# One low split in eight moved from VectorE to GpSimd, and TensorE's high products put ahead of its wait for the low part

## The chip, the cores and the metric

The kernel runs on the 8 cores of one Trainium2 chip, each with its own TensorE, VectorE, ScalarE, GpSimd, SyncE and DMA engines. The cores work without any exchange: each owns 64 of the 512 tokens and repeats what it needs of the tokens before. The metric is device time in microseconds (us) of the slowest core.

## The reference, cut to what matters

The reference is one decoder layer: three groups of heads, an output projection, and a gated MLP with a short convolution. The change lies in what follows the heads, all in float32:

```
x = x + einsum('bsm,md->bsd', mix, w_out[l])             # 2048 x 2048
h = rmsnorm(x, norm2_g[l])
u = causal_dwconv(einsum('bsd,df->bsf', h, ffn_up[l]), ffn_conv[l])   # 2048 x 11264, width 3
u_gate, u_val = split(u, 2, axis=-1)
x = x + einsum('bsf,fd->bsd', silu(u_gate) * u_val, ffn_down[l])      # 5632 x 2048
return rmsnorm(x, final_g)
```

## The kernel before, in words

A product of two float32 matrices is taken in three products of a rounded type: each operand is split into a high part (its value rounded to fp32r) and a low part (the rest), and high x high, low x high and high x low are summed in PSUM. For the weights the split is made on the core: ScalarE copies the raw weights into `far_hi` (L1712, `far_high`), and VectorE subtracts, `far_lo` = raw - `far_hi` (L1718, `far_low`).

All weights of this stage come as 148 units of 1 MB (128 x 2048 floats), in the order in which they are used. SyncE loads them (L407, `load_far`) into 12 slots of `ffn_raw`. A slot may be loaded again when VectorE has made the low parts of both halves of the unit in it (semaphore `far_lo_done`). A unit has two halves of 128 x 1024, numbered q = 0 to 295. The split parts lie in rings of 6 halves (`FRING`); ScalarE may overwrite a place when TensorE has used the half six before it (`far_used`).

The stage has 30 blocks of 512 output columns:

- the output projection: 4 blocks of 8 halves (q = 0 to 31)
- the up-projection: 22 blocks of 8 halves (q = 32 to 207)
- the down-projection: 4 blocks of 22 halves (q = 208 to 295).

In a half (`half(b, hh)`) TensorE waits until the low part is there, and takes its products in the order of the two 512-column quarters: in the first two projections three for each (activation high x weight high, high x low, low x high; L1654), in the down-projection two (L1661).

Between the halves the engines also do the work on the block before, at places that are fixed by hand. With hh the number of the half in its block, TensorE turns the finished block at hh = 2 (`TURN_AT`), ScalarE takes the sums of the block before out of PSUM at hh = 3 (`TAKE_AT`), and both VectorE and ScalarE have their `late` work at hh = 6 (`WORK_AT`), right behind the split of half 6. For a block of the up-projection that is the convolution on VectorE (three multiplies by the taps, L1828, and two sums, L1834 and L1835) and, on ScalarE, SiLU (L1761) after every first block of a pair; after every second VectorE also multiplies the two halves of the gate (L1841), ScalarE rounds the product (L1764) and VectorE takes its low part (L1844). ScalarE waits for the convolution before it goes on to the high part of half 7, and VectorE needs that for the low part of half 7. So one round of the up-projection is, on VectorE: low part of half 7, low parts of halves 0 to 6 of the next block, convolution, and a short wait for ScalarE.

GpSimd has nothing to do in this stage. In the heads it adds a mask to ten tiles of a bias table (L1148), a TENSOR_TENSOR with both inputs in SBUF.

The code that the change touches:

Of the kernel before, what the change touches and what calls it, by code (L numbers as in the profile page):

```python
# [21 lines left out]
ALU = mybir.AluOpType  # L22
# [41 lines left out]
OWN_STEPS = UNIT // PAIR  # L64
FHALF = 2 * QW
FRING = 6

TAKE_AT, TURN_AT, WORK_AT = 3, 2, 6

# [114 lines left out]
def program(nc, t):  # L184
    with ExitStack() as ctx:
# [63 lines left out]
        def wait_raw_free(sp, u):  # L249

            sp.wait_ge(lo_done, 8 if u < 2 else 4 * (SPLIT_AT[STREAM[u]] + 1))
# [139 lines left out]
            arrived, before = far_in[f % FAR]  # L391
            engine.wait_ge(arrived, before + 16 * (f // FAR + 1))

        def load_far(sp, last):
            for f in range(far_loaded[0], last):
                s = f % FAR
                if f < FAR - RAW:

                    if f == 0:
                        sp.wait_ge(q_used, 4 * N_SPLIT)  # L400
                elif f < FAR:
                    u = max(u for u in range(len(STREAM)) if u % RAW == s - (FAR - RAW))
                    wait_raw_free(sp, u)
                else:

                    sp.wait_ge(far_lo_done, 2 * (f - FAR + 1))
                sp.dma_start(far[:, s, :], t["ffn"][f, :, :]).then_inc(far_in[s][0], 16)  # L407
            far_loaded[0] = max(far_loaded[0], last)
# [1183 lines left out]
        with ExitStack() as c5, nc.Block() as block:  # L1592
# [14 lines left out]
            ss1, r2 = sb(c5, "x1_ss", [NQ, CB]), sb(c5, "rms2", [NQ, 1])  # L1607
            ss3, r3 = sb(c5, "x2_ss", [OWN, CB]), sb(c5, "rms3", [OWN, 1])
            (par5, mix_hi, mix_lo, blk_taken, blk_turned, x1_v, sq_a, h2f_v, h2_a, h2_v, n2_a, r2_v, conv_f, silu_f, gf_v,
             gh_a, gl_v, fin_ps, sum2_v, sum3_v, x2_v, n3_a, fin_v, out_s) = sems(  # L1610
                "ffn_", "par_in mix_hi mix_lo block_taken block_turned x1 squares h2_block h2_hi h2_lo n2_root rms2 conv "
                "silu g_block g_hi g_lo fin_ps squares2_sum squares3_sum x2 n3_root scaled3 out_stored")
            ACC, TURN, FIN = bank[0:2], bank[2:4], bank[4:6]

            def units_by(b):
                return FIRST_HALF[b + 1]

            @block.sync
            def _(sp):
                for dst, name in ((xr, "x_own"), (g2, "g2"), (fw, "ffn_conv"), (own_ok, "own_ok")):  # L1620
                    sp.dma_start(dst[:], t[name]).then_inc(par5, 16)
                load_far(sp, N_FFN)

                sp.wait_ge(far_used, units_by(UP0 - 1))
                sp.dma_start(fg[0:OWN, :], bass.AP(tensor=t["final_g"].tensor, offset=0, ap=[[0, OWN], [1, D_MODEL]]))\
                    .then_inc(par5, 16)
                for c in range(CB):
                    sp.wait_ge(fin_v, c + 1)
                    sp.dma_start(t["out"][:, c * QW:(c + 1) * QW], x2[0:OWN, c * QW:(c + 1) * QW]).then_inc(out_s, 16)
                sp.wait_ge(out_s, 16 * CB)  # L1630

            @block.tensor
            def _(pe):
                def half(b, hh):
                    q = FIRST_HALF[b] + hh
                    s = q % FRING
                    acc = ACC[b % 2]
                    pe.wait_ge(far_lo_done, q + 1)
                    if hh == 0 and 2 <= b < UP0 + 2:
                        pe.wait_ge(x1_v, b - 1)  # L1640
                    elif hh == 0 and b >= 2:
                        pe.wait_ge(blk_taken, b - 1 - UP0)
                    n = 4 * BLOCK_UNITS[b]
                    for kk in range(2):
                        k = 2 * hh + kk
                        hi, lo = (f[:, s, kk * QW:(kk + 1) * QW] for f in (f_hi, f_lo))
                        if b < DOWN0:
                            a = mix_hl if b < UP0 else h2_hl
                            if b < UP0 and k == 0:
                                pe.wait_ge(mix_lo, 1)  # L1650
                            if b == UP0 and k % JB == 0:
                                pe.wait_ge(h2_v, k // JB + 1)
                            for i, (x, w) in enumerate(((a[:, 0, k, :], hi), (a[:, 0, k, :], lo), (a[:, 1, k, :], hi))):
                                m = nc.tensor.matmul(acc[0:NQ, :], x, w, start=(k == 0 and i == 0), stop=(k == n - 1 and i == 2))  # L1654
                        else:

                            if b == DOWN0 and k % JB == 0:
                                pe.wait_ge(gl_v, k // JB + 1)
                            both, high = (acc[:], g_hl[:, k, :], hi), (acc[0:OWN, :], g_hl[:, k, 0:OWN], lo)
                            for i, (o, x, w) in enumerate((both, high) if k == 0 else (high, both)):  # L1660
                                m = nc.tensor.matmul(o, x, w, start=(k == 0 and i == 0), stop=(k == n - 1 and i == 1))  # L1661
                    m.then_inc(far_used, 1)

                def turn(b):

                    if b < UP0:
                        pe.wait_ge(x1_v, b + 1)
                    else:
                        pe.wait_ge(blk_taken, b + 1 - UP0)
                    if b >= 2:  # L1670

                        if b < UP0 + 2:
                            pe.wait_ge(h2f_v, b - 1)
                        else:
                            pe.wait_ge(conv_f, b - UP0 - 1)
                    for j in range(JB):
                        src = x1[:, b * QW + j * P:b * QW + (j + 1) * P] if b < UP0 else taken[0:NQ, b % 2, j * P:(j + 1) * P]
                        m = nc.tensor.transpose(TURN[b % 2][:, j * NQ:(j + 1) * NQ], src, cst[0:NQ, K_ID, 0:NQ])
                    m.then_inc(blk_turned, 1)

                def finish(c):

                    pe.wait_ge(blk_taken, N_UPB + c + 1)
                    if c >= 2:
                        pe.wait_ge(x2_v, c - 1)
                    f = FIN[c % 2][0:OWN, :]
                    nc.tensor.matmul(f, cst[:, K_ID, 0:OWN], taken[:, c % 2, :], start=True, stop=False)  # L1687
                    nc.tensor.matmul(f, cst[:, K_ID, OWN:2 * OWN], taken[:, c % 2, :], start=False, stop=False)  # L1688
                    nc.tensor.matmul(f, cst[0:NQ, K_ID, HALO:NQ], x1[:, c * QW:(c + 1) * QW], start=False, stop=True)\  # L1689
                        .then_inc(fin_ps, 1)  # L1690

                for b in range(N_BLOCK + 1):
                    for hh in range(2 * BLOCK_UNITS[b] if b < N_BLOCK else 0):
                        half(b, hh)
                        if hh == TURN_AT and 0 < b <= DOWN0:
                            turn(b - 1)
                        if hh == TURN_AT and b > DOWN0:
                            finish(b - 1 - DOWN0)
                finish(CB - 1)

            far_split = {"hi": 0, "lo": 0}

            def far_half(q):
                return far[:, q // 2 % FAR, q % 2 * FHALF:(q % 2 + 1) * FHALF]

            def far_high(act):
                q = far_split["hi"]
                if q % 2 == 0:
# [5 lines left out]

            def far_low(dve):
                q = far_split["lo"]
                dve.wait_ge(far_hi_done, q + 1)
                nc.vector.tensor_tensor(f_lo[:, q % FRING, :], far_half(q), f_hi[:, q % FRING, :].bitcast(F32), ALU.subtract)\  # L1718
                    .then_inc(far_lo_done, 1)
                far_split["lo"] += 1  # L1720

            @block.scalar
            def _(act):
# [19 lines left out]
                def late(b):  # L1743
                    if b < UP0:
# [6 lines left out]
                        nc.scalar.activation(h2_hl[:, 0, b * JB:(b + 1) * JB, :], h2f[:], ACT.Copy).then_inc(h2_a, 1)  # L1751
                        if b == UP0 - 1:

                            act.wait_ge(sum2_v, 1)
                            nc.scalar.activation(r2[:], r2[:], ACT.Sqrt, bias=eps_t[0:NQ, :], scale=1.0 / D_MODEL)\
                                .then_inc(n2_a, 1)
                    elif b < DOWN0:
# [22 lines left out]
                early(N_BLOCK - 1)  # L1780
                late(N_BLOCK - 1)

                act.wait_ge(sum3_v, 1)
                nc.scalar.activation(r3[:], r3[:], ACT.Sqrt, bias=eps_t[0:OWN, :], scale=1.0 / D_MODEL).then_inc(n3_a, 1)  # L1784

            @block.vector
            def _(dve):
# [9 lines left out]
                def late(b):  # L1797
                    if b < UP0:
# [10 lines left out]
                        if b == UP0 - 1:  # L1809

                            dve.wait_ge(sq_a, UP0)
                            nc.vector.tensor_reduce(r2[:], ss1[:], AX.X, ALU.add).then_inc(sum2_v, 1)
                            dve.wait_ge(n2_a, 1)
                            link(dve, nc.vector.reciprocal(r2[:], r2[:]))
                            nc.vector.tensor_tensor(r2[:], r2[:], own_ok[:], ALU.mult).then_inc(r2_v, 1)
# [44 lines left out]
                            late(b - 1)  # L1860
                late(N_BLOCK - 1)

                nc.vector.tensor_reduce(r3[:], ss3[:], AX.X, ALU.add).then_inc(sum3_v, 1)
                dve.wait_ge(n3_a, 1)
                link(dve, nc.vector.reciprocal(r3[:], r3[:]))
                dve.wait_ge(par5, 80)
# [148 lines left out]
```

## Time and profile before

| what | value |
|---|---|
| time, median of 3 runs | 1132.21 us (1131.2 to 1132.36) |
| the profiled execution: its own time | 1142.85 us |
| its span, on the slowest core (core 0) | 1141.1 us |
| spans of the 8 cores | 1120.4 to 1141.1 us |
| granted TensorE clock, mean by core | 0.935 to 0.983 |
| busy share on core 0: TensorE, VectorE, ScalarE, GpSimd | 91%, 70%, 56%, 2% |

The profiled execution is 10.6 us above the median of the runs, and its own time 1.75 us above its span. Busy shares are means over stages with different limits; the stages are told apart by windows of time. On core 0 the output projection runs from 690 us, the up-projection from about 742 us, and the down-projection from 1017 us. The granted clock is given in tenths or as a fraction of full speed; 1.00 is 2.4 GHz. In the rows PE is TensorE (its products), PEld its weight loads, DVE VectorE, ACT ScalarE, POOL GpSimd and SP SyncE; L1718 is line 1718 of the kernel. In a window each engine stands with its busy microseconds and, in brackets, its instructions; then come the granted clock, the mean busy share of the 16 DMA engines, and GB/s. `w_lo` is the low part of the weights in the heads (L296), made by the same subtraction on 128x512.

### The profile page before, as it was taken

How to read it: one execution, taken by the hardware profiler on the slowest of the kernel's cores; microseconds unless marked ns; L12 is line 12 of the kernel's file. 1: busy time of each engine (PE TensorE's matmuls, PEld its weight loads, DVE VectorE, ACT ScalarE, POOL GpSimd, SP SyncE). 2: the span in 40 equal slices, each digit the busy share in tenths (PEclk: the TensorE clock that was granted, in tenths of full speed). 3: DMA queues.
4: the chain of work that ended last, by engine and by line, in shares of the span. 5: the costliest groups of instructions: out<-in, count | busy, mean ns of one | idle time of the engine just before them, and what ended most of it. 6: DMA issues, size and time to landing. Idle time of an engine off the chain costs nothing. (4 is left out here: it accounts for less than half of the span.)

```text
span 1141.1 us, 13348 instructions; the slowest of 8 cores (1120.4 to 1141.1 us)
## 1 busy us (share of the span) xinstructions
PE 1040.6 (91%) x5075; PEld 753.8 (66%) x5075; DVE 794.7 (70%) x1205; ACT 635.5 (56%) x993; POOL 19.0 (2%) x23
## 2 busy tenths in 40 slices
PE   6987999999997999998999988998999989989996
PEld 4576877878776787887888644555555555545663
DVE  4678577675765343345364378988999899989995
ACT  6465475564653232334243347776776677668884
POOL 0005000000000000000000000000000000000000
PEclk9988999999999999998888878999999999997887
DMA  9463222232221332343453398999999999999994
GB/s 283 131 163 123 75 74 98 88 111 74 75 84 65 121 130 92 111 148 118 141 175 120 118 325 251 342 343 330 347 336 325 333 333 325 333 328 332 342 338 134
DMA packets 35590, 231.48 MB, mean 203 GB/s; under 512 B 4911, under 2 KB 5167, under 8 KB 8389
## 3 DMA queue, kind: packets, MB, share of 16 engines
q1 hardware_dynamic: 35527, 230.64, 60.2%
q8 instruction: 40, 0.66, 0.2%
q14 instruction: 23, 0.19, 0.1%
HBM read 230.08 MB, written 2.07 MB: 203 GB/s over the span
## 5 line engine op out<-in xcount | busy, mean ns | idle before, releaser
L1718 DVE TENSOR_TENSOR far_lo<-ffn_raw,far_hi 128x1024 fp32r<-128x1024 f32 x296 | 339.6, 1219 | 27.7 <-ACT far_hi L1712 27.5
L1712 ACT ACTIVATE far_hi<-ffn_raw 128x1024 fp32r<-128x1024 f32 x296 | 288.8, 1046 | 10.1 <-PE bank L1654 5.0
L1654 PE MATMUL bank<-far_hi,h_parts 128*66 128x512 f32 x704 | 228.8, 396 | 24.8 <-DVE far_lo L1718 24.8
L347 PE MATMUL bank<-h_hi,w_hi 128*128 128x512 f32 x512 | 218.0, 426 | 11.4 <-DVE w_lo L519 11.4
L296 DVE TENSOR_TENSOR w_lo<-w_raw,w_hi 128x512 fp32r<-128x512 f32 x237 | 156.4, 704 | 82.9 <-ACT w_hi L290 82.3
L347 PE MATMUL bank<-h_lo,w_hi 128*128 128x512 f32 x512 | 206.5, 403 | 0.0
L347 PE MATMUL bank<-h_hi,w_lo 128*128 128x512 f32 x512 | 206.1, 402 | 0.0
L290 ACT ACTIVATE w_hi<-w_raw 128x512 fp32r<-128x512 f32 x240 | 140.3, 624 | 81.4 <-PE bank L347 75.7
L1654 PEld LDWEIGHTS bank<-far_hi,h_parts 128*66 128x66 f32 x704 | 96.2, 137 | 97.8 <-DVE far_lo L1718 35.4
L1654 PE MATMUL bank<-far_lo,h_parts 128*66 128x512 f32 x352 | 138.7, 394 | 0.0
L347 PEld LDWEIGHTS bank<-h_hi,w_hi 128*128 128x128 f32 x512 | 100.9, 197 | 29.4 <-DVE w_lo L519 11.4
L347 PEld LDWEIGHTS bank<-h_lo,w_hi 128*128 128x128 f32 x512 | 100.4, 196 | 22.0
L347 PEld LDWEIGHTS bank<-h_hi,w_lo 128*128 128x128 f32 x512 | 101.0, 197 | 15.9
L1661 PE MATMUL bank<-far_lo,ffn_g_parts 128*64 128x512 f32 x176 | 76.7, 439 | 6.1 <-DVE far_lo L1718 6.1
L1661 PE MATMUL bank<-far_hi,ffn_g_parts 128*128 128x512 f32 x176 | 76.2, 436 | 0.0
L1654 PEld LDWEIGHTS bank<-far_lo,h_parts 128*66 128x66 f32 x352 | 48.2, 137 | 29.2
L353 PE MATMUL bank<-w_hi,h_hi 128*70 128x256 f32 x176 | 54.2, 308 | 4.5 <-DVE att_q L1474 3.6
L353 PE MATMUL bank<-w_lo,h_hi 128*70 128x256 f32 x176 | 50.9, 289 | 0.0
L353 PE MATMUL bank<-w_hi,h_lo 128*70 128x256 f32 x176 | 50.7, 288 | 0.0
L1661 PEld LDWEIGHTS bank<-far_hi,ffn_g_parts 128*128 128x128 f32 x176 | 38.3, 218 | 17.3 <-issue 1.2
L1654 PE MATMUL bank<-far_hi,mix_parts 128*66 128x512 f32 x128 | 42.6, 410 | 5.1 <-DVE far_lo L1718 5.1
L914 ACT ACTIVATE dn_YB<-bank 64x128 f32<-64x128 f32 x60 | 16.2, 270 | 50.4 <-PE bank L762 49.7
(309 smaller groups left out, 1193.3 us busy)
## 6 DMA issues: line engine op xcount, KB each, us to landing
ffn_raw<-in_ffn SPq DMA_DIRECT2D x148, 1024.0 KB, 9.4
w_raw<-in_weights SPq DMA_DIRECT2D x60, 1024.0 KB, 5.3
x_t<-in_x_t SPq DMA_DIRECT2D x3, 1024.0 KB, 13.1
w_raw<-in_weights SPq DMA_DIRECT2D x8, 256.0 KB, 11.4
bias_rows<-bias_row SPq DMA_DIRECT2D x10, 149.0 KB
bias_tab<-bias_rows SPq DMA_DIRECT2D x10, 132.0 KB
x_t<-in_x_t SPq DMA_DIRECT2D x2, 512.0 KB, 7.0
cst<-in_cst SPq DMA_DIRECT2D x1, 768.0 KB, 18.7
```

The lines of the kernel that those rows point to most:

```text
L290: nc.scalar.activation(w_hi[:, q % RING, :], raw_quarter(q), ACT.Copy).then_inc(hi_done, 1)
L296: nc.vector.tensor_tensor(w_lo[:, q % RING, :], raw_quarter(q), w_hi[:, q % RING, :].bitcast(F32), ALU.subtract).then_inc(lo_done, 1)
L347: m = nc.tensor.matmul(PB[n % 2][:], a[:, s, c], b[:, k, :], start=(k == 0 and i == 0), stop=(k == KT - 1 and i == 2))
L353: m = nc.tensor.matmul(PQ[0:NC, 0:PAIR], a[:, kt, C0:SEQ], b[:, s, c], start=(kt == 0 and i == 0), stop=(kt == KT - 1 and i == 2))
L914: nc.scalar.activation(paired(YB[r, :])[:, :, r], paired(W[0][r, 0:SEQ // 2])[:, :, r], ACT.Copy)\
L1654: m = nc.tensor.matmul(acc[0:NQ, :], x, w, start=(k == 0 and i == 0), stop=(k == n - 1 and i == 2))
L1661: m = nc.tensor.matmul(o, x, w, start=(k == 0 and i == 0), stop=(k == n - 1 and i == 1))
L1712: nc.scalar.activation(f_hi[:, q % FRING, :], far_half(q), ACT.Copy).then_inc(far_hi_done, 1)
L1718: nc.vector.tensor_tensor(f_lo[:, q % FRING, :], far_half(q), f_hi[:, q % FRING, :].bitcast(F32), ALU.subtract)\
```

## The change

Of the 176 halves of the up-projection, the 22 whose number is divisible by 8 (half 0 of each block) get their low part from GpSimd, with the same subtraction on the same data; VectorE skips them. A semaphore of its own, `lp_v` (`far_lo_pool`), counts them. What waited for `far_lo_done` now waits for the count that is left to VectorE, and for `lp_v` where a half is GpSimd's: TensorE (`wait_low`) and SyncE ahead of a load (`low_taken`).

TensorE now waits for the high part at the start of a half. In the first two projections it takes the four products with weight-high, then waits for the low part, then takes the two with weight-low. In the down-projection it takes the first product with weight-high, waits for the low part, and takes the other three. The number of products and of weight loads is the same.

Two semaphores (`sum2_v`, `sum3_v`) become one that counts to two (`sum_v`).

```
+POOL_EVERY = 8
...
+            def pooled(q):
+                return FIRST_HALF[UP0] <= q < FIRST_HALF[DOWN0] and q % POOL_EVERY == 0
...
+            def low_taken(sp, f):
+                by = pooled_by(2 * f + 2)
+                sp.wait_ge(far_lo_done, 2 * f + 2 - by)
+                if by:
+                    sp.wait_ge(lp_v, by)
...
+            @block.gpsimd
+            def _(pool):
+                for q in range(FIRST_HALF[N_BLOCK]):
+                    if pooled(q):
+                        pool.wait_ge(far_hi_done, q + 1)
+                        nc.gpsimd.tensor_tensor(f_lo[:, q % FRING, :], far_half(q), f_hi[:, q % FRING, :].bitcast(F32),
+                                                ALU.subtract).then_inc(lp_v, 1)
...
+                def wait_low(pe, q):
+                    if pooled(q):
+                        pe.wait_ge(lp_v, pooled_by(q) + 1)
+                    else:
+                        pe.wait_ge(far_lo_done, q + 1 - pooled_by(q))
...
-                    pe.wait_ge(far_lo_done, q + 1)
+                    pe.wait_ge(far_hi_done, q + 1)
...
-                            for i, (x, w) in enumerate(((a[:, 0, k, :], hi), (a[:, 0, k, :], lo), (a[:, 1, k, :], hi))):
-                                m = nc.tensor.matmul(acc[0:NQ, :], x, w, start=(k == 0 and i == 0), stop=(k == n - 1 and i == 2))
...
+                            nc.tensor.matmul(acc[0:NQ, :], a[:, 0, k, :], hi, start=(k == 0), stop=False)
+                            nc.tensor.matmul(acc[0:NQ, :], a[:, 1, k, :], hi, start=False, stop=False)
+                        wait_low(pe, q)
+                        for k, lo in zip(ks, los):
+                            m = nc.tensor.matmul(acc[0:NQ, :], a[:, 0, k, :], lo, start=False, stop=(k == n - 1))
...
+                        nc.tensor.matmul(acc[:], g_hl[:, k0, :], his[0], start=(k0 == 0), stop=False)
+                        wait_low(pe, q)
...
             def far_low(dve):
                 q = far_split["lo"]
+                far_split["lo"] += 1
+                if pooled(q):
+                    return
                 dve.wait_ge(far_hi_done, q + 1)
```

## Rows read from the trace of the kernel before

**Rows 1.** Windows, core 0: us, PE, PEld, DVE, ACT, POOL, clock, DMA, GB/s

```profile
742.00:840.00 98.00, 89.90 (x406) 52.33 (x405) 86.43 (x108) 68.61 (x81) 0.00 (x0) 1.00 1.00 340
840.00:940.00 100.00, 90.47 (x409) 52.62 (x408) 89.55 (x112) 66.59 (x79) 0.00 (x0) 1.00 0.97 332
940.00:1027.00 87.00, 77.46 (x347) 44.88 (x345) 78.24 (x98) 57.54 (x68) 0.00 (x0) 1.00 0.97 327
```

**Rows 2.** Chain of core 0, two up-projection blocks: start, us, what

```profile
873.10 1.05 ACT far_hi L1712
874.17 7.28 DVE far_lo L1718 x7
...
885.62 1.05 ACT far_hi L1712
886.70 7.24 DVE far_lo L1718 x7
...
898.60 1.05 ACT far_hi L1712
```

**Rows 3.** Timeline of core 0, VectorE, one block: start, us, instruction, idle before

```profile
874.17 9.17 DVE L1718 TENSOR_TENSOR far_lo<-ffn_raw,far_hi 128x1024 fp32r<-128x1024 f32 x8 [0.52 <-ACT far_hi L1712]
886.70 2.36 DVE L1718 TENSOR_TENSOR far_lo<-ffn_raw,far_hi 128x1024 fp32r<-128x1024 f32 x2 [1.44 <-ACT far_hi L1712]
```

**Rows 4.** Timeline of core 0, ScalarE, the same block

```profile
873.10 4.84 ACT L1712 ACTIVATE far_hi<-ffn_raw 128x1024 fp32r<-128x1024 f32 x5
877.84 0.66 ACT L1733 ACTIVATE block_taken<-bank,rms 66x512 f32<-66x512 f32 x1
885.29 0.42 ACT L1761 ACTIVATE ffn_u<-ffn_u 128x256 f32<-128x256 f32 x1 [3.94 <-DVE ffn_u L1835]
```

**Rows 5.** Waits of core 0 in 850 to 1020 us: who for whom, us, times, longest

```profile
PEld bank L1654 <- DVE far_lo L1718: 23.5, 14, 1.9
PE bank L1654 <- DVE far_lo L1718: 16.7, 14, 1.4
```

**Rows 6.** Window 742 to 840 us of core 4, columns as in rows 1

```profile
742.00:840.00 98.00, 98.00 (x398) 58.82 (x397) 87.18 (x108) 65.89 (x77) 0.00 (x0) 0.81 0.96 323
```

**Rows 7.** Tile w_lo, VectorE: ns min/median/max; 110-600 us, then 90-107 us

```profile
L296 DVE TENSOR_TENSOR w_lo<-w_raw,w_hi x199: 677/685/696, 111.4 to 598.9; 128x512 fp32r<-128x512 f32 x199
...
L296 DVE TENSOR_TENSOR w_lo<-w_raw,w_hi x5: 966/1746/1753, 92.9 to 106.5; 128x512 fp32r<-128x512 f32 x5
```

**Rows 8.** Timeline of core 0, 90 to 107 us: VectorE and GpSimd

```profile
90.92 15.98 POOL L1148 TENSOR_TENSOR bias_tab<-bias_tab,pad_keys 66x512 f32<-66x512 f32 x10 [37.03 <-DMA bias_tab<-bias_rows]
...
94.60 0.41 DVE L1052 TENSOR_TENSOR dn_T<-dn_T,bank 128x256 f32<-128x256 f32 x1
...
97.55 1.50 DVE L1001 TENSOR_TENSOR dn_LL<-dn_AT,cst 128x256 f32<-128x256 f32 x1
98.98 1.77 DVE L860 SCALAR_TENSOR_TENSOR dn_kp<-dn_cr,dn_cw,dn_kp 128x510 f32<-128x510 f32 x1
```

**Rows 9.** The same two VectorE forms on core 0, 107 to 600 us: busy us, mean ns, idle

```profile
L860 DVE SCALAR_TENSOR_TENSOR dn_kp<-dn_cr,dn_cw,dn_kp 128x510 f32<-128x510 f32 x4 | 3.0, 743 | 0.0
L1001 DVE TENSOR_TENSOR dn_LL<-dn_AT,cst 128x256 f32<-128x256 f32 x5 | 2.1, 418 | 0.0
```

**Rows 10.** Timeline of core 3, GpSimd, from 89.5 us

```profile
89.54 2.55 POOL L1148 TENSOR_TENSOR bias_tab<-bias_tab,pad_keys 66x512 f32<-66x512 f32 x2 [35.88 <-DMA bias_tab<-bias_rows]
```

**Rows 11.** GpSimd's groups on core 0: busy us, mean ns, idle before, releaser

```profile
L1148 POOL TENSOR_TENSOR bias_tab<-bias_tab,pad_keys 66x512 f32<-66x512 f32 x10 | 16.0, 1631 | 37.0 <-DMA bias_tab<-bias_rows 37.0
```

**Rows 12.** Chain of core 0, output projection and start of the up-projection

```profile
689.01 1.15 DVE far_lo L1718
690.15 0.04 issue
690.20 17.95 PE bank L1654 x66
...
731.10 11.02 PE bank L1654 x48
742.12 1.13 DVE far_lo L1718
```

**Rows 13.** Chain of core 0, end of the down-projection

```profile
1095.78 28.46 DMA ffn_raw<-in_ffn
...
1126.63 2.43 PE bank L1661 x8
```

**Rows 14.** Waits of core 0 in 1027 to 1140 us

```profile
ACT far_hi L1712 <- DMA ffn_raw<-in_ffn: 4.8, 4, 2.0
DVE far_lo L1718 <- ACT far_hi L1712: 4.0, 6, 1.6
```

**Rows 15.** Window 1027 to 1080 us of core 2, columns as in rows 1

```profile
1027.00:1080.00 53.00, 52.97 (x192) 27.85 (x192) 52.23 (x47) 45.18 (x52) 0.00 (x0) 1.00 1.00 340
```

More of the change, by code:

```diff
@@ L392, in wait_far, with load_far @@
             engine.wait_ge(arrived, before + 16 * (f // FAR + 1))
-        def load_far(sp, last):
+        def load_far(sp, last, taken=None):
             for f in range(far_loaded[0], last):
@@ L403, in load_far @@
                     wait_raw_free(sp, u)
+                elif taken:
+                    taken(sp, f - FAR)
                 else:
@@ L1609, in program @@
             (par5, mix_hi, mix_lo, blk_taken, blk_turned, x1_v, sq_a, h2f_v, h2_a, h2_v, n2_a, r2_v, conv_f, silu_f, gf_v,
-             gh_a, gl_v, fin_ps, sum2_v, sum3_v, x2_v, n3_a, fin_v, out_s) = sems(
+             gh_a, gl_v, fin_ps, sum_v, lp_v, x2_v, n3_a, fin_v, out_s) = sems(
                 "ffn_", "par_in mix_hi mix_lo block_taken block_turned x1 squares h2_block h2_hi h2_lo n2_root rms2 conv "
-                "silu g_block g_hi g_lo fin_ps squares2_sum squares3_sum x2 n3_root scaled3 out_stored")
+                "silu g_block g_hi g_lo fin_ps squares_sum far_lo_pool x2 n3_root scaled3 out_stored")
             ACC, TURN, FIN = bank[0:2], bank[2:4], bank[4:6]
@@ L1616, in units_by, with far_half, pooled_by @@
                 return FIRST_HALF[b + 1]
+            def far_half(q):
+                return far[:, q // 2 % FAR, q % 2 * FHALF:(q % 2 + 1) * FHALF]
+            def pooled(q):
+                return FIRST_HALF[UP0] <= q < FIRST_HALF[DOWN0] and q % POOL_EVERY == 0
+            def pooled_by(q):
+                return sum(pooled(i) for i in range(q))
+            def low_taken(sp, f):
[3 more added lines that the diff above has]
+                    sp.wait_ge(lp_v, by)
             @block.sync
@@ L1621, in _ @@
                     sp.dma_start(dst[:], t[name]).then_inc(par5, 16)
-                load_far(sp, N_FFN)
+                load_far(sp, N_FFN, low_taken)
                 sp.wait_ge(far_used, units_by(UP0 - 1))
@@ L1643, in half @@
                     n = 4 * BLOCK_UNITS[b]
[L1644 to L1648, printed above, removed]
+                    ks = (2 * hh, 2 * hh + 1)
+                    his, los = ([f[:, s, kk * QW:(kk + 1) * QW] for kk in range(2)] for f in (f_hi, f_lo))
+                    if b < DOWN0:
+                        a = mix_hl if b < UP0 else h2_hl
+                        for k, hi in zip(ks, his):
                             if b < UP0 and k == 0:
@@ L1652, in half @@
                                 pe.wait_ge(h2_v, k // JB + 1)
-                            for i, (x, w) in enumerate(((a[:, 0, k, :], hi), (a[:, 0, k, :], lo), (a[:, 1, k, :], hi))):
-                                m = nc.tensor.matmul(acc[0:NQ, :], x, w, start=(k == 0 and i == 0), stop=(k == n - 1 and i == 2))
[L1655 to L1661, printed above, removed]
+                            nc.tensor.matmul(acc[0:NQ, :], a[:, 0, k, :], hi, start=(k == 0), stop=False)
[3 more added lines that the diff above has]
+                            m = nc.tensor.matmul(acc[0:NQ, :], a[:, 0, k, :], lo, start=False, stop=(k == n - 1))
+                    else:
+                        if b == DOWN0 and 2 * hh % JB == 0:
+                            pe.wait_ge(gl_v, 2 * hh // JB + 1)
+                        k0, k1 = ks
+                        nc.tensor.matmul(acc[:], g_hl[:, k0, :], his[0], start=(k0 == 0), stop=False)
+                        wait_low(pe, q)
+                        nc.tensor.matmul(acc[0:OWN, :], g_hl[:, k0, 0:OWN], los[0], start=False, stop=False)
+                        nc.tensor.matmul(acc[0:OWN, :], g_hl[:, k1, 0:OWN], los[1], start=False, stop=False)
+                        m = nc.tensor.matmul(acc[:], g_hl[:, k1, :], his[1], start=False, stop=(k1 == n - 1))
                     m.then_inc(far_used, 1)
@@ L1701, in program @@
             far_split = {"hi": 0, "lo": 0}
-            def far_half(q):
-                return far[:, q // 2 % FAR, q % 2 * FHALF:(q % 2 + 1) * FHALF]
             def far_high(act):
@@ L1719, in far_low @@
                     .then_inc(far_lo_done, 1)
-                far_split["lo"] += 1
             @block.scalar
@@ L1752, in late @@
                         if b == UP0 - 1:
-                            act.wait_ge(sum2_v, 1)
+                            act.wait_ge(sum_v, 1)
                             nc.scalar.activation(r2[:], r2[:], ACT.Sqrt, bias=eps_t[0:NQ, :], scale=1.0 / D_MODEL)\
@@ L1781, in _ @@
                 late(N_BLOCK - 1)
-                act.wait_ge(sum3_v, 1)
+                act.wait_ge(sum_v, 2)
                 nc.scalar.activation(r3[:], r3[:], ACT.Sqrt, bias=eps_t[0:OWN, :], scale=1.0 / D_MODEL).then_inc(n3_a, 1)
@@ L1811, in late @@
                             dve.wait_ge(sq_a, UP0)
-                            nc.vector.tensor_reduce(r2[:], ss1[:], AX.X, ALU.add).then_inc(sum2_v, 1)
+                            nc.vector.tensor_reduce(r2[:], ss1[:], AX.X, ALU.add).then_inc(sum_v, 1)
                             dve.wait_ge(n2_a, 1)
@@ L1861, in _ @@
                 late(N_BLOCK - 1)
-                nc.vector.tensor_reduce(r3[:], ss3[:], AX.X, ALU.add).then_inc(sum3_v, 1)
+                nc.vector.tensor_reduce(r3[:], ss3[:], AX.X, ALU.add).then_inc(sum_v, 1)
                 dve.wait_ge(n3_a, 1)
```

## The prediction

> **What bounds the kernel now.** I read the windows by stage first. In the up-projection VectorE is busy 88 to 90% of the time, TensorE about 90% at full clock, ScalarE 66 to 70%, and the DMA engines 97% or more [rows 1]. Three resources that near their limit cannot be told apart by shares, so the chain that ended last comes next. In the up-projection it is a round on VectorE: the high part of half 7 from ScalarE, then eight low parts on end, then the convolution, then the next high part [rows 2]. The reader should see that it repeats: 873.10 to 885.62 is 12.52 us and 885.62 to 898.60 is 12.98, so a pair of blocks takes 25.5 us, and 22 blocks are 11 pairs. The waits agree: it is TensorE that waits for low parts, 14 times in 850 to 1020 us and at most 1.4 to 1.9 us at a time [rows 5]. So a microsecond more or less on VectorE in a round is a microsecond of the round, as long as neither DMA nor TensorE takes over.
>
> Around it, the output projection is TensorE's: the chain is on L1654 from 690.20 to 742.12 us [rows 12]. The end is the DMA's: it stands on the last load from 1095.78 on for 28.46 us [rows 13].
>
> **The low part moved to GpSimd.** Eight low parts take 9.17 us from the first start to the last end, each recorded with 1.22 us; so they start (9.17 - 1.22) / 7 = 1.14 us apart [rows 3]; two take 2.36, and 2.36 - 1.22 is 1.14 as well. Taking one away gives back 1.14 us a round.
>
> What comes in its place is an instruction of GpSimd with both inputs in SBUF, while VectorE's next low part also has both inputs in SBUF. The trace has that meeting once, in the heads, where GpSimd adds ten tiles from 90.92 us [rows 8]. VectorE's low split of 128x512 takes 685 ns through 110 to 600 us (677 to 696, 199 of them) and 1746 ns (median of five) beside GpSimd [rows 7]: 1.06 us more. Other forms with two SBUF inputs show the same: 1.50 us instead of 0.42, 1.77 instead of 0.74 [rows 8, 9], that is 1.08 and 1.03 more, whatever their own length. One with an input in PSUM takes 0.41 us in the middle of it [rows 8]. So the added time belongs to the GpSimd instruction, and VectorE stands still through it. The Trainium skill puts it as a rule ("SBUF — State Buffer", section "Who interferes with whom"): a VectorE instruction with two SBUF inputs and a GpSimd instruction that reads SBUF exclude each other for the whole instruction. The 1746 ns against 685 agree with it, and it speaks against this change.
>
> GpSimd's tile there has 512 elements a partition, the new one 1024. Its cost has three possible prices.
> - Twice the standstill: 2 x 1.06 = 2.12 us.
> - Twice its time without a VectorE rival: two in 2.55 us on core 3 [rows 10], 1.275 each, so 2.55.
> - Twice its mean among VectorE's work, 1.631 [rows 11], so 3.26. That counts its waiting for VectorE too.
>
> I take 2.12, the row nearest to what is asked, since it is itself a standstill of a low split. Below it: if 0.2 of the 1.06 us do not grow with length (1.275 alone against 1.06 shows about that much outside the standstill), it is 1.92. A gain needs a standstill under 1.14 us; that is the first rival. The tile there has 66 partitions and the new one 128; I count the elements of a partition only, which no row tests for GpSimd.
>
> The Trainium skill has a figure of its own ("GPSIMD Engine Reference", section "Performance versus the Vector engine"): 4497 ns for a tensor_tensor of 2048 float32, so about 2.25 us here, an estimate. By it the term below would be 21 x (2.25 - 1.14) = 23.3 us instead of 20.6.
>
> Where it falls in the round: ScalarE's five high parts from 873.10 take 4.84 us [rows 4], 0.95 apart, so half 0's is ready at 873.10 + 0.95 + 1.05 = 875.10. VectorE is then at half 7's low part (874.17 + about 1.2 = 875.35). GpSimd has it next, to 875.35 + 2.12 = 877.47. Half 1's high part is there at 876.05, and VectorE could have started at it then, but stands until 877.47. Before, it came to half 1 at 874.17 + 2 x 1.14 = 876.45. The round gets 1.0 us longer (2.12 - 1.14 = 0.98). Nothing later in the round absorbs it: VectorE's low parts run on end and ScalarE waits 3.94 us for the convolution [rows 4].
>
> The first of the 22 falls into the output projection's tail, where TensorE leads [rows 12]; 21 count: **21 x 0.98 = +20.6 us**.
>
> **The high products ahead.** In the up-projection TensorE waits for VectorE [rows 5]; taking four of six products early moves its wait, and the round stays VectorE's. It also covers the GpSimd result: at 11.02 / 48 = 0.23 us a product [rows 12], half 7's two low ones end about 875.35 + 0.46 = 875.8 and half 0's four high ones at 876.7, and it then idles 0.8 us until 877.5. That is under the 1.4 to 1.9 that it idles now. At a clock of 0.81 TensorE is busy throughout, with 398 products in 98 us [rows 6]; a pair has 2 x (48 + 4) = 104, hence 25.6 us. The new pair is 25.5 + 2 x 0.98 = 27.5, so VectorE would still lead on such a core, and a lower clock adds nothing.
>
> In the output projection TensorE leads, and it gains once, at the start: the first low part is made in 689.01 to 690.15 and it starts at 690.20 [rows 12]. Four products can now be taken in that time; at 17.95 / 66 = 0.27 us each: **-1.1 us**. Afterwards the low parts lie ready. At the very end one product of the last half is taken ahead: 2.43 / 8 = **-0.3 us** [rows 13]. The added wait in each half is nothing in a queue that runs ahead of its products; without that cover, 32 halves of the output projection at 0.05 us (the issue gap of 0.04 in [rows 12]) would be 1.6.
>
> **Loads.** SyncE's loads wait for one count more; behind a waiting load stand only the later loads. A slot frees 1 us later in a round that is itself 1 us longer, and 8 units in 27.5 us need 305 GB/s where 340 were moved [rows 1]: the queue will be less full, and more units stand ready when the down-projection starts. There ScalarE waits 4.8 us for loads and VectorE 4.0 for ScalarE [rows 14]. I take **-3.0 us** back from it; nothing, or all 4.8, are the bounds. GpSimd's queue holds nothing else, and the joined semaphore adds no work.
>
> **Sum.** 20.6 - 1.1 - 0.3 - 3.0 = +16.2 us. In the profiled execution 1142.85 would become 1159.1; it lies 10.6 us above the median, with the same rounds, so I add the sum to the median: 1132.2 + 16.2 = **1148.4**. Own range: with 1.92 us, 21 x 0.78 = 16.4, sum +12.0, 1144; with 2.55, 21 x 1.41 = 29.6, sum +25.2, 1157.
>
> **Rivals.**
> - *Faster: GpSimd runs beside VectorE.* Then half 1's low part starts at 876.05 instead of 876.45, when its high part comes, and with three high parts 0.95 apart VectorE may save up to 1.14 a round, 24 us. But the loads take over: DMA moved 332 and 327 GB/s in 840 to 1027 us and 340 at a share of 1.00 [rows 1, 15], so there are only 100 x 8/340 + 87 x 13/340 = 5.7 us to gain. With 1.1 and 0.3: -7.1, 1125. It decides if the standstill is under 1.14 us, the spacing of low parts. Against it: five low splits and two other forms [rows 7 to 9]. Chance 0.08.
> - *No change:* a standstill of 1.2 to 1.4 us (GpSimd hardly slower on 1024 elements than on 512) gives 21 x 0.2 = 4 us, which the -4.4 cancel: 1132. Nothing in the rows speaks for such a price; 0.04.
> - *Much slower: GpSimd takes 3.26 us,* its mean among VectorE's work, and all of it stands in the round: 21 x 2.12 = 44.5, less 4.4: +40, 1172. For it: the rounding to fp32r on output, which its instructions here do not have. Against it: 3.26 contains its waits. Chance 0.13.
>
> My forecast has 0.75. A measurement of this kernel tells about 0.2% (2.3 us) from no change. Faster 0.08, same 0.04, slower 0.88. The range has to leave out at most 2 in 10: the faster case and the longest of the slow ones stay outside, so 1139 (a round longer by only 0.55 us: 11.5 - 4.4) to 1166 (by 1.8 us: 37.8 - 4.4 = 33.4).
>
> **What the profile after would show.** Right: GpSimd has 22 instructions of 128x1024 at 2.1 to 2.6 us; one low part of VectorE in each round, half 1's, records about 2.3 to 3.3 us or starts late, all others 1.22; a pair of blocks takes 27.1 to 28.4 us; the DMA share in the up-projection falls to about 0.9; ScalarE's wait for loads at the end shrinks. Wrong: all of VectorE's low parts at 1.22 us and a pair of at most 24.8 us with a DMA share of 1.00 (the first rival). What would make it wrong: that GpSimd gives way to VectorE for a while, or that its time is not proportional to the elements of a partition.

## The result, and the profile after

The changed kernel is slower: 1154.76 us median of 4 runs (1152.83 to 1157.03) against 1132.28 (1131.2 to 1133.18) of the kernel before; ratio 1.0194, 95% interval 1.018 to 1.0209. That is +22.5 us, where +16.2 (1148.4) were forecast and 1139 to 1166 was the range. The profiled execution took 1152.83 us, its slowest core (core 1) 1150.6; the cores lie between 1143.8 and 1150.6.

The windows of core 1 after, with the columns and stretches of [rows 1]:

```profile
742.00:840.00 98.00, 87.26 (x378) 48.30 (x376) 83.97 (x94) 60.01 (x70) 17.37 (x7) 0.98 0.89 306
840.00:940.00 100.00, 86.08 (x374) 47.09 (x373) 84.87 (x95) 62.14 (x73) 17.38 (x7) 1.00 0.88 305
940.00:1027.00 87.00, 75.61 (x326) 41.05 (x325) 75.15 (x83) 55.55 (x66) 14.88 (x6) 1.00 0.87 301
```

Every engine but GpSimd is less busy than before, and so are the DMA engines: nothing took over as the bound, the round itself became longer. VectorE's busy time even counts the time in which it stands. One round of the up-projection shows why. First VectorE's timeline on core 1, then GpSimd's, then ScalarE's (start, us, instruction, idle before):

```profile
925.70 1.23 DVE L1756 TENSOR_TENSOR far_lo<-ffn_raw,far_hi 128x1024 fp32r<-128x1024 f32 x1 [0.52 <-ACT far_hi L1747]
927.59 3.79 DVE L1756 TENSOR_TENSOR far_lo<-ffn_raw,far_hi 128x1024 fp32r<-128x1024 f32 x2 [0.67 <-ACT far_hi L1747]
```

```profile
926.69 2.48 POOL L1656 TENSOR_TENSOR far_lo<-ffn_raw,far_hi 128x1024 fp32r<-128x1024 f32 x1 [11.56 <-ACT far_hi L1747]
```

```profile
924.62 4.83 ACT L1747 ACTIVATE far_hi<-ffn_raw 128x1024 fp32r<-128x1024 f32 x5
```

Half 7's low part ends at 926.93. GpSimd has started half 0's at 926.69 and ends at 929.17. VectorE's next, half 1's, starts at 927.59, as soon as its high part is there (924.62 + 2 x 0.95 + 1.05 = 927.57), but two of them take until 931.38 where [rows 3] has 2.36 us for two. The difference of 1.43 us is the part of the standstill behind GpSimd's instruction that falls into this record. By tile, all 274 of VectorE's low parts (ns min/median/max):

```profile
L1756 DVE TENSOR_TENSOR far_lo<-ffn_raw,far_hi x274: 1208/1217/2673, 672.8 to 1135.5; 128x1024 fp32r<-128x1024 f32 x137
```

and GpSimd's group on the page (busy us, mean ns):

```profile
L1656 POOL TENSOR_TENSOR far_lo<-ffn_raw,far_hi 128x1024 fp32r<-128x1024 f32 x22 | 54.6, 2482 | 589.0 <-ACT far_hi L1747 589.0
```

The median of 1217 ns is that of before (1218); the longest is 2673. The waits of core 1 in 850 to 1020 us, and then in 1027 to 1150, answer to [rows 5] and [rows 14]:

```profile
PEld bank L1690 <- POOL far_lo L1656: 13.6, 12, 1.1
...
PE bank L1690 <- POOL far_lo L1656: 7.8, 12, 0.7
```

```profile
ACT far_hi L1747 <- DMA ffn_raw<-in_ffn: 7.4, 4, 4.3
```

TensorE's products wait for GpSimd at most 0.7 us a round and its weight loads 1.1, near the 0.8 that was worked out. But at the end ScalarE waits for loads 7.4 us, not less than the 4.8 of before: the term of -3.0 us did not come.

To see where the 22.5 us lie I cut the stage into three on each core: from the first high part to the square root of the second norm (the output projection and the first seven halves of the up-projection), from there to the last product of the gate (21 rounds with a GpSimd part, and one without), and from there to the last high part (the rest of the down-projection). Means over the 8 cores, of one profiled execution each, in us; the last column is the mean time of a pair of blocks over ten pairs. In the kernels with every eighth half on GpSimd 19 of these 20 rounds have a GpSimd part, with every sixteenth 9, so the price of one is the pair's growth times ten, divided by 19 or 9:

| kernel | output projection | up | down | sum | pair |
|---|---|---|---|---|---|
| before | 58.5 | 280.3 | 98.9 | 437.7 | 25.52 |
| after | 59.1 | 302.3 | 99.2 | 460.6 | 27.52 |
| a_high_first | 56.5 | 279.9 | 100.7 | 437.1 | 25.50 |
| b_pool_only | 58.2 | 302.2 | 100.7 | 461.1 | 27.52 |
| c_side_sub | 56.5 | 326.1 | 100.3 | 482.9 | 29.68 |
| d_side_set | 56.5 | 279.9 | 100.2 | 436.7 | 25.50 |
| g_half_cols | 56.9 | 291.8 | 99.0 | 447.8 | 26.58 |
| h_every_16 | 57.6 | 290.6 | 100.0 | 448.1 | 26.46 |
| e_act_late_7 | 55.9 | 260.7 | 115.6 | 432.1 | 23.75 |
| f_pool_act_late_7 | 56.4 | 283.9 | 99.4 | 439.6 | 25.86 |

The up column carries the result. In the kernel before two cores had a lower clock: in the first column's stage six cores have 0.94 and take 57.0 to 57.8 us, the other two 0.80 and 62; in the up column it is 279.9 or 280.0 us against 281.4, in a pair a difference of 0.08. In the groups of runs from g_half_cols on, many executions of every kernel, the one before too, had cores with a lower clock, so their times have wide intervals, and the stages of the profiles, which agree on all 8 cores in the up column to 0.2 us, are read instead.

### The profile page after: what moved, and what is told of

Read it like the earlier page. It is cut to its first block and busy times, and to the rows that moved or that the text cites. A ratio compares the mean times of both kernels' runs of the same rounds, so it can differ in the third digit from the quotient of the medians.

```text
span 1150.6 us, 13468 instructions; the slowest of 8 cores (1143.8 to 1150.6 us)
## 1 busy us (share of the span) xinstructions
PE 1039.2 (90%) x5075; PEld 736.1 (64%) x5075; DVE 803.8 (70%) x1183; ACT 634.9 (55%) x993; POOL 73.0 (6%) x45
## 5 line engine op out<-in xcount | busy, mean ns | idle before, releaser
L1756 DVE TENSOR_TENSOR far_lo<-ffn_raw,far_hi 128x1024 fp32r<-128x1024 f32 x274 | 348.0, 1332 | 44.5 <-ACT far_hi L1747 44.5
L348 PE MATMUL bank<-h_hi,w_hi 128*128 128x512 f32 x512 | 213.8, 418 | 10.0 <-DVE w_lo L522 10.0
L348 PE MATMUL bank<-h_lo,w_hi 128*128 128x512 f32 x512 | 202.2, 395 | 0.0
L348 PE MATMUL bank<-h_hi,w_lo 128*128 128x512 f32 x512 | 201.9, 394 | 0.0
L1686 PE MATMUL bank<-far_hi,h_parts 128*66 128x512 f32 x352 | 141.0, 401 | 21.0 <-ACT far_hi L1747 21.0
L1687 PE MATMUL bank<-far_hi,h_parts 128*66 128x512 f32 x352 | 139.2, 396 | 0.0
L1690 PE MATMUL bank<-far_lo,h_parts 128*66 128x512 f32 x352 | 112.6, 401 | 14.9 <-POOL far_lo L1656 12.3
L348 PEld LDWEIGHTS bank<-h_hi,w_hi 128*128 128x128 f32 x512 | 97.8, 191 | 27.9 <-DVE w_lo L522 10.0
L348 PEld LDWEIGHTS bank<-h_lo,w_hi 128*128 128x128 f32 x512 | 97.3, 190 | 21.6
L1656 POOL TENSOR_TENSOR far_lo<-ffn_raw,far_hi 128x1024 fp32r<-128x1024 f32 x22 | 54.6, 2482 | 589.0 <-ACT far_hi L1747 589.0
L1690 PEld LDWEIGHTS bank<-far_lo,h_parts 128*66 128x66 f32 x352 | 45.2, 137 | 60.2 <-POOL far_lo L1656 22.1
L1695 PE MATMUL bank<-far_hi,ffn_g_parts 128*128 128x512 f32 x88 | 37.7, 429 | 5.8 <-ACT far_hi L1747 5.8
```

The lines of the kernel that those rows point to most:

```text
L348: m = nc.tensor.matmul(PB[n % 2][:], a[:, s, c], b[:, k, :], start=(k == 0 and i == 0), stop=(k == KT - 1 and i == 2))
L1656: nc.gpsimd.tensor_tensor(f_lo[:, q % FRING, :], far_half(q), f_hi[:, q % FRING, :].bitcast(F32), ALU.subtract).then_inc(lp_v, 1)
L1686: nc.tensor.matmul(acc[0:NQ, :], a[:, 0, k, :], hi, start=(k == 0), stop=False)
L1687: nc.tensor.matmul(acc[0:NQ, :], a[:, 1, k, :], hi, start=False, stop=False)
L1690: m = nc.tensor.matmul(acc[0:NQ, :], a[:, 0, k, :], lo, start=False, stop=(k == n - 1))
L1695: nc.tensor.matmul(acc[:], g_hl[:, k0, :], his[0], start=(k0 == 0), stop=False)
```

## The experiments

The rival to the standstill is that the loss comes from the change itself: the new order of products, its second wait, or the handing over of a half through another engine and semaphore.

**One part alone: the order of products.** No half goes to GpSimd, everything else is as in the changed kernel.

```
             def pooled(q):
 
-                return FIRST_HALF[UP0] <= q < FIRST_HALF[DOWN0] and q % POOL_EVERY == 0
+                return False
...
```

> The order of TensorE's products of the changed kernel alone; VectorE makes all low parts, GpSimd none. Standstill theory (all of the loss is VectorE standing still while GpSimd reads): the loss is gone, a pair of blocks is back at 25.5 us, and the earlier start of the output projection leaves -1.0 to -1.4: about 1131 us. Rival (the order of the products, or its second wait in each half, costs time, by itself or by a lower granted clock in the output projection): 1134 us or more, with the output projection longer than the 57 us of before.

Measured: 1131.73 us median, ratio to the kernel before 0.9988 (0.9979 to 0.9998). The pair is back at 25.50 us, all low parts lie within 1208 to 1228 ns on the 8 cores, and the first stage is 0.5 to 1.3 us shorter than on the six cores of before. By its times the order of products gains 1.4 us (0.0012 of 1133.01; by the interval 0.2 to 2.4), the size of the two small terms of the sum (-1.1 and -0.3), and it has no part in the loss. The stages show the gain in the first column alone: the down column is 100.7 us, against 97.6 to 99.9 on the six cores, and the sum is no shorter.

**The other part alone: GpSimd with the old order.**

```
-                    pe.wait_ge(far_hi_done, q + 1)
+                    wait_low(pe, q)
...
+                            for i, (x, w) in enumerate(((a[:, 0, k, :], hi), (a[:, 0, k, :], lo), (a[:, 1, k, :], hi))):
+                                m = nc.tensor.matmul(acc[0:NQ, :], x, w, start=(k == 0 and i == 0), stop=(k == n - 1 and i == 2))
```

> GpSimd's 22 low parts with the old order of products. Standstill theory: a pair of blocks takes 27.5 to 27.6 us as in the changed kernel, the time is 1155 to 1157 us. Rival (the high products ahead do hide something of GpSimd's 2.48 us, or the order itself makes the loss): TensorE waits for GpSimd and the pair is longer than 28.5 us, 1165 or more; or the loss is gone, below 1140.

Measured: 1156.52 us, ratio 1.0209 (1.0187 to 1.023), a pair of 27.52 us. Against a_high_first its first column is 1.6 us longer; by h_every_16 below about 1.0 of it is the first of the 22 halves, which falls there, and the rest would be the lost start. In the rounds the high products ahead hide nothing that was seen, and make nothing worse.

**The standstill by itself.** VectorE makes all low parts; GpSimd makes a subtraction of the same size on a tile that is idle by then, at the same moments, and no engine waits for it before the end.

```
...
+                for q in range(FIRST_HALF[UP0] + 8, FIRST_HALF[DOWN0], 8):
+                    pool.wait_ge(far_hi_done, q + 1)
...
+                    nc.gpsimd.tensor_tensor(side[:, 0:FHALF], old[:, 0:FHALF].bitcast(F32), old[:, 32:32 + FHALF].bitcast(F32), ALU.subtract).then_inc(lp_v, 1)
```

> Run a_high_first, and beside it GpSimd makes 21 subtractions of 128x1024 from one idle tile into another at the moments at which it would make its low parts (half 0 of each block of the up-projection but the first); nothing waits for them and VectorE makes all low parts, so the standstill is measured by itself. Standstill theory: in each of 21 rounds one low part of VectorE grows from 1.22 by 2.1 to 2.5 us; +44 to +52 us over a_high_first, about 1177 us. Rival (the loss comes from handing the half over: the data, the semaphore, the order of the round): no wait depends on GpSimd here, so the time of a_high_first, 1131 us.

Measured: 1178.6 us, ratio 1.0402 (1.0379 to 1.0424), 46.9 us above a_high_first. One round of core 6, VectorE and then GpSimd:

```profile
883.75 11.37 DVE L1761 TENSOR_TENSOR far_lo<-ffn_raw,far_hi 128x1024 fp32r<-128x1024 f32 x8 [0.52 <-ACT far_hi L1752]
```

```profile
884.75 2.48 POOL L1661 TENSOR_TENSOR mix_parts<-mix_parts 128x1024 fp32r<-128x1024 f32 x1 [12.69 <-ACT far_hi L1752]
```

Eight low parts take 11.37 us instead of the 9.17 of [rows 3]: 2.20 more, 21 times 46.2. GpSimd works on other data and nothing is handed over. So VectorE stands for 2.20 of GpSimd's 2.48 us.

**The same without reading.** Three fills of 128x1024 in place of each subtraction.

```
-                    nc.gpsimd.tensor_tensor(side[:, 0:FHALF], old[:, 0:FHALF].bitcast(F32), old[:, 32:32 + FHALF].bitcast(F32), ALU.subtract).then_inc(lp_v, 1)
+                    nc.gpsimd.memset(side[:, 0:FHALF].bitcast(F32), 0.0).then_inc(lp_v, 1)
```

> As c_side_sub, but each subtraction is replaced by three fills of 128x1024 with zero, which read nothing and keep GpSimd as busy (2.5 to 3 us a round). If only a GpSimd instruction that reads SBUF stops VectorE: the time of a_high_first, 1131 us, and all low parts at 1.22. If any GpSimd instruction on SBUF does: +45 us or more.

Measured: 1131.5 us, ratio 0.999 (0.9975 to 1.0004), equal to a_high_first. A round of core 4, GpSimd and VectorE:

```profile
884.91 0.95 POOL L1661 MEMSET mix_parts<- 128x1024 f32 x1 [9.99 <-ACT far_hi L1760]
...
886.94 0.96 POOL L1669 MEMSET mix_parts<- 128x1024 f32 x1
```

```profile
883.94 9.18 DVE L1769 TENSOR_TENSOR far_lo<-ffn_raw,far_hi 128x1024 fp32r<-128x1024 f32 x8 [0.52 <-ACT far_hi L1760]
```

GpSimd is busy from 884.91 to 887.90, and the eight low parts take their 9.18 us. So neither GpSimd's being busy nor its writing stops VectorE here. What the fills leave out is the reading, and with it the arithmetic; no run tells these two apart. The Trainium skill draws the line at the reading ("SBUF — State Buffer", section "Who interferes with whom"): a VectorE instruction with two SBUF inputs contends with a GpSimd instruction that reads SBUF, not with one that only writes it. Both runs agree: 11.37 us and 9.18.

**Half the columns.** GpSimd takes 512 of a half's 1024 columns, VectorE the rest.

```
...
-                if pooled(q):
-                    return
+                w = QW if pooled(q) else FHALF
...
```

> The changed kernel, but in each of its 22 halves GpSimd takes 512 of the 1024 columns and VectorE the other 512. Standstill theory, with the standstill in proportion to the elements: GpSimd's instruction takes about 1.25 us, of which VectorE stands about 1.1, and VectorE gives up half a low part (about 0.55 us): +0.5 to 0.6 a round, a pair of 26.5 to 26.7, 1143 to 1146 us. Rival (most of the standstill is a fixed cost of any GpSimd instruction): +1.3 a round or more, a pair above 28, 1160 us or more.

GpSimd's instruction takes 1.38 us; core 0's eight low parts, one of them of half length:

```profile
876.94 9.74 DVE L1754 TENSOR_TENSOR far_lo<-ffn_raw,far_hi 128x1024 fp32r<-128x1024 f32 x8 [0.52 <-ACT far_hi L1746]
```

That is 0.57 us a round more than 9.17, against 1.07 with whole halves, and the pair grows by 1.08 instead of 2.02. VectorE saves about 0.54 (1.22 less the 0.685 of a low split of 512 columns, [rows 7]), so it stands about 1.1 us, half of 2.20: the standstill goes with the elements, and the part of it that might not have grown with length (the bound of 1.92) is not there. The time was 1156.53 us, ratio 1.0114 (1.0014 to 1.0213); the interval is wide, and the same kernel was run once more.

> The kernel of g_half_cols once more, for a time with a narrow interval. Its round grew by 0.57 us in the trace. Standstill theory: 22 x 0.57 = 12.5 over a_high_first: 1143 to 1146 us. Rival (fixed cost): 1160.

1145.86 us, ratio 1.0051 (0.9997 to 1.0106). By the interval this can't be told from the kernel before; the up column of both profiles (291.8 each time) is what settles the size.

**Half the number.** `POOL_EVERY = 16`, 11 halves.

> The changed kernel with every sixteenth low part on GpSimd, 11 in all, so in every second block. Standstill theory: 11 x 1.07 = 11.8 over a_high_first: 1143 us, a pair of 26.5 to 26.6. Rival (the first of them makes a change of state, such as another clock or a fuller queue, and the number matters little): 1150 us or more, or under 1137.

The up column grows by 10.7 us over a_high_first for the ten halves that fall in it: 1.07 each. Rounds with a GpSimd part and without alternate on core 2:

```profile
878.75 8.34 DVE L1756 TENSOR_TENSOR far_lo<-ffn_raw,far_hi 128x1024 fp32r<-128x1024 f32 x6 [0.67 <-ACT far_hi L1747]
890.90 9.17 DVE L1756 TENSOR_TENSOR far_lo<-ffn_raw,far_hi 128x1024 fp32r<-128x1024 f32 x8 [0.52 <-ACT far_hi L1747]
```

The round without it is as before, so there is no lasting state. The time was 1163.29 us, ratio 1.0234 (1.015 to 1.0319), a time that would fit the rival; the up column does not. In the profiled execution the excess lies ahead of the stage: it begins between 669.8 and 698.9 us, by core, where the changed kernel's begins at 668.9 to 674.5, and then takes 446.7 to 449.5 us on every core.

> The kernel of h_every_16 once more, for a time with a narrow interval. The up-projection grew by 10.6 us in the trace. Standstill theory: about 1.07 for each of 11, 1142 to 1145 us. Rival (a change of state by the first): 1150 or more, or under 1137.

1149.57 us, ratio 1.0065 (1.0002 to 1.0128), and the up column is 290.5 again, with the stage beginning at 670.9 to 674.4 us.

**The limit behind the round.** The forecast's fast rival was capped by the loads. This run takes time out of the round without GpSimd: ScalarE makes the high part of half 7 first and does its late work behind it.

```
...
-                        if hh == WORK_AT and b:
+                        if hh == WORK_AT + 1 and b:
...
```

> Run a_high_first (no GpSimd), and ScalarE makes the high part of half 7 before its late work on the last block, not behind it, so VectorE need not wait for it after the convolution (1.44 and 0.52 us in a pair). If the loads are the next limit, as the forecast's fast rival has it: VectorE could do a pair in 23.9, the loads allow 24.7 to 25.0, 5 to 7 us less than a_high_first, about 1126 us, the DMA share 0.99 or more and ScalarE waiting for loads in the up-projection. If VectorE's round is the only limit: 11 x 1.6 = 17 us less, 1114 us. If ScalarE becomes late elsewhere: no gain.

The pair fell to 23.75 us, 19.2 us off the up column: not to the 24.7 to 25.0 at which the loads were expected to hold it. From 740 to 985 us ScalarE waited for no load on any core. But 14.9 came back in the down column, where it waited 29 to 34 us for them. Windows of core 3, up and down, with the columns of [rows 1], and the end of its chain:

```profile
840.00:940.00 100.00, 96.48 (x443) 57.02 (x442) 96.18 (x117) 73.62 (x86) 0.00 (x0) 1.00 1.00 340
...
990.00:1100.00 110.00, 93.37 (x323) 47.46 (x322) 92.40 (x86) 77.36 (x85) 0.00 (x0) 0.98 1.00 338
```

```profile
1008.62 28.09 DMA ffn_raw<-in_ffn
...
1037.57 33.29 DMA ffn_raw<-in_ffn
...
1071.21 36.74 DMA ffn_raw<-in_ffn
```

The loads run at a share of 1.00 and 338 to 340 GB/s throughout, and the chain stands on them from 1008.62 to 1107.95 us, the last load. The stage as a whole is 5.0 us shorter than a_high_first on the mean of 8 cores, the low end of the 5 to 7 that were expected of the loads: they are the limit of the two projections together, not of each. The measured time was 1140.2 us, ratio 0.9958 (0.9899 to 1.0018); the same kernel was run twice more:

> The kernel of e_act_late_7 once more, for a time with a narrow interval. Its stages in that trace: up-projection 19 us shorter, down-projection 15 us longer than a_high_first. If the loads are the limit of the two together, 4 to 6 us under a_high_first and 5 to 7 us under the kernel before: 1125 to 1128 us, ratio 0.994 to 0.996. If the down-projection was long only by accident: 1113 to 1118 us.

> The kernel of e_act_late_7 on another chip, since the cores of the two before were disturbed in many runs and its interval reached across 1. Loads as the limit: ratio to the kernel before 0.994 to 0.996. VectorE's round as the only limit: 0.985.

They gave 1140.69 us, ratio 0.9978 (0.9907 to 1.0048), and 1145.08 us, ratio 1.0052 (0.9992 to 1.0112). The sum of the stages was 430.8 and 431.1 us, so it is 5.0 to 6.3 us under a_high_first in all three profiles. Each interval contains 1: that this kernel beats the one before in time is likely by its stages but not shown by its runs.

**Both together.** The changed kernel with ScalarE's order of e_act_late_7.

> The changed kernel with that order on ScalarE. Standstill theory: VectorE's round, at 23.9 a pair without GpSimd, becomes 23.9 + 2 x 1.07 = 26.0, longer than the loads' 24.7: 1137 to 1141 us, and 10 to 15 us above e_act_late_7. Rival (the slack of VectorE behind the loads takes up GpSimd's standstill): the time of e_act_late_7.

A pair takes 25.86 us, 2.11 more than e_act_late_7, so the up-projection pays for the standstill in full. The stage is 7.5 us longer than there (439.6 against 432.1; 10 to 15 were expected), since the down-projection no longer waits as long for loads. Time 1149.54 us, ratio 1.0072 (1.0019 to 1.0125). Where the round is shorter than the loads, part of the standstill is taken up, but not all.

This run also shows the meeting from GpSimd's side, as half 7's low part now ends at another moment. Two rounds of core 1, GpSimd and then VectorE's half 7:

```profile
886.62 2.39 POOL L1656 TENSOR_TENSOR far_lo<-ffn_raw,far_hi 128x1024 fp32r<-128x1024 f32 x1 [10.15 <-ACT far_hi L1747]
899.62 2.82 POOL L1656 TENSOR_TENSOR far_lo<-ffn_raw,far_hi 128x1024 fp32r<-128x1024 f32 x1 [10.61 <-ACT far_hi L1747]
```

```profile
885.06 1.22 DVE L1756 TENSOR_TENSOR far_lo<-ffn_raw,far_hi 128x1024 fp32r<-128x1024 f32 x1
...
898.97 1.22 DVE L1756 TENSOR_TENSOR far_lo<-ffn_raw,far_hi 128x1024 fp32r<-128x1024 f32 x1
```

In the first, VectorE is done at 886.28, before GpSimd starts, and GpSimd takes 2.39 us. In the second, VectorE is busy until 900.19, 0.57 us into GpSimd's record, and GpSimd takes 2.82. The two values alternate on all 8 cores. So GpSimd waits for a low part that VectorE has under way, as VectorE waits for GpSimd. In the changed kernel half 7's low part ends 0.24 us into GpSimd's record (926.93 against 926.69), and 2.48 is 0.09 more than 2.39: that much of it is waiting.

## Why the prediction was right or wrong, point by point

- **What bounds the kernel:** right. VectorE's round leads the up-projection: it answers to 2.20 us of standstill in each round by 46.9 us of time (c_side_sub).
- **The place of the standstill:** right. It falls on half 1's low part, 1.43 us of it seen in its record, and nothing later absorbs it.
- **Its price:** 2.12 us were taken from a low split of 512 elements standing 1.06; the standstill is 2.20, and the round grew by 1.07 instead of 0.98. Over 21 rounds that is 22.4 us (302.3 - 279.9) instead of 20.6. The Trainium skill's figure ("GPSIMD Engine Reference", section "Performance versus the Vector engine"), halved, was an estimate of 2.25 us; GpSimd's instruction measured 2.48 (2.39 where it did not wait), and VectorE stood for 2.20.
- **The number of rounds:** wrong by one. The first half on GpSimd was taken to hide behind TensorE in the output projection's tail. At a granted clock of 0.94 the first column is 57.7 to 57.9 in h_every_16 and 57.5 to 57.9 in its second run, which have that half on GpSimd, against 56.4 to 56.6 in a_high_first: +1.0 us or a little more, and g_half_cols has 0.5 to 0.6. With TensorE's old order it is 58.1 to 58.3 in b_pool_only against 57.0 to 57.8 on the six cores of the kernel before, which agrees but is spread wider. So 22 count. Why the tail does not hide it no run tells.
- **The high products ahead:** the time of a_high_first is lower by the forecast -1.4 us, but its interval is 0.2 to 2.4. The earlier start is seen in the first column; the 0.3 us at the end is not shown by itself, and the sum of the stages does not show the gain.
- **The loads giving back 3.0 us:** this step failed. The DMA share fell as forecast, to 0.88, yet the down-projection took 99.2 us against 98.9, and in c_side_sub, at a share of 0.83 to 0.86 in the up column, 100.3. Over all kernels of the table but e_act_late_7 it lies between 98.9 and 100.7 us and does not follow the share. The rows say why. The window of the down column on core 1 after, and on core 6 of c_side_sub:

```profile
1033.30:1134.20 100.90, 94.54 (x334) 53.89 (x334) 93.11 (x84) 80.55 (x91) 0.00 (x0) 0.87 0.96 323
```

```profile
1058.90:1159.00 100.10, 93.21 (x334) 50.26 (x334) 93.16 (x85) 80.72 (x90) 0.00 (x0) 0.98 0.97 324
```

  100.9 us at 323 GB/s are 32.6 MB, 100.1 at 324 are 32.4; the kernel before moved 99.9 us at 327, 32.7 MB, in the same stretch of core 0. The bytes still to come at that point are the same within 0.3 MB, less than a third of one unit: SyncE can be no more than 12 slots ahead, and by these bytes the loads were as far ahead before the change. Slack of the loads can't be saved up beyond the ring. The other direction shows it too: in e_act_late_7 the ring had run down, and 116.4 us at 327 GB/s, 38.1 MB, some five units more, were left (core 3).
- **The sum:** 22 x 1.07 - 1.4 + 0 = 22.1 us, against 22.5 measured. The forecast fell short in three terms, all to the same side: 3.0 us of loads, 1.8 of price and 1.1 of the 22nd round. That the new sum meets the time within 0.4 us is in part luck, as the -1.4 is uncertain by 1 us and the measured time also holds the lower clock named below.
- **The rivals:** the fast one fell, since the standstill is 2.20 and not under 1.14; its cap by the loads, 5.7 us, was borne out by e_act_late_7 for the stage as a whole (5.0 to 6.3), though the loads did not hold the up-projection itself. The price of 3.26 us fell as well: of GpSimd's 2.48 us only about 0.09 are waiting (f_pool_act_late_7).

Left open: in the profiled execution of the changed kernel the output projection had a granted clock of 0.85 to 0.92 on all cores (0.94 in a_high_first and b_pool_only), and took 58.4 to 59.8 us, where h_every_16, with the same order and the same first half, took 57.7 to 57.9 at 0.94. No run tells what lowered it; it is 0.5 to 2.1 us there.

## What to carry to other kernels

Before work is moved from VectorE to GpSimd, price it by what VectorE loses, not by what GpSimd has free. Here both instructions read two operands from SBUF, and VectorE stood for nearly the whole GpSimd instruction: 2.20 us for 1.14 saved. Look for such a meeting in the trace of before; here the heads had one, and its standstill, doubled, came within 4% of the price. And ask whether slack given to a queue of loads can be kept: here the ring of 12 slots was as full before as after, and the slack gave nothing back.

## What the runs showed of the hardware that had not been expected

GpSimd's subtraction took 1.38 us for 512 elements a partition and 2.48 for 1024, so 1.10 per 512 and 0.28 besides; VectorE stood for about 1.1 and 2.20, as much as the growing part. The two engines wait for each other in either order: GpSimd took 2.39 us with VectorE's low part done before it, and 2.82 with one that ended 0.57 us into its record. Three fills of 0.95 to 0.96 us each, in the same place, cost VectorE nothing. With all 8 cores loading at once, a core still moved 340 GB/s at a DMA share of 1.00 (e_act_late_7).
